# Query latents with channels on the partitions, and a different order of weight loads in a two-layer decoder trunk

## The edit

The query latents are computed with channels on the partitions, in three products of 64 columns instead of one of 384. Their squares are summed by products with ones, and the root and the gain are applied by ScalarE and VectorE on 64 columns; the three turns and the three scalings of ScalarE are gone. The sum of x's squares is taken after the last chunk and not after the seventh, with one more product. Eight warm-up products run at the start instead of three, and the two between the layers have 128 columns instead of 256. The gains are loaded from ScalarE's queue. SyncE loads all of `pw1`, nine slabs before the gathers and seven after the gather before the last has landed. The second layer's keys are loaded behind the eighth slab of `w_q1` instead of behind the first of `pw2`.

```diff
-PW1_EARLY = 8
-POOL_SLABS = 4
+PW1_EARLY = 9
...
-            sp.dma_start(gains[:, :], t["gains"]).then_inc(S("in_gains"), 16)
...
-                if n == first["pw1"] + PW1_EARLY + POOL_SLABS:
+                if n == first["pw1"] + PW1_EARLY:
                     g = GROUPS * STEPS[0] - 2
                     sp.wait_ge(S(f"uv_landed{g % UV}"), 16 * (g // UV + 1))
-                if by_pool(n):
-                    continue
...
-                if n == first["pw2"]:
+                if n == first["w_q1"] + KC - 1:
                     sp.wait_ge(S("scored"), STEPS[0])
                     sp.dma_start(keys[:, :, :], t["keys1"]).then_inc(S("in_keys"), 16)
...
-                if layer == 0:
-                    n = first["pw1"] + PW1_EARLY
-                    pool.wait_ge(S("slab_used"), n + POOL_SLABS - RING)
-                    at = n % RING
-                    pool.dma_start(ring[:, at:at + POOL_SLABS, :], t["pw1"][PW1_EARLY:PW1_EARLY + POOL_SLABS].rearrange("k p c -> p k c")
-                                   ).then_inc(S("slabs_pooled"), 16)
...
-        def keep_warm(pe, n, where):
+        def keep_warm(pe, n, where, cols=256):
             for _ in range(n):
-                pe.matmul(bank[where][:, 0:256], ones[:, :], warm_rows[:, :], start=True, stop=True)
+                pe.matmul(bank[where][:, 0:cols], ones[:, :], warm_rows[:, 0:cols], start=True, stop=True)
...
-                keep_warm(pe, 1, 1)
+                keep_warm(pe, 1, 1, P)
...
-            keep_warm(pe, 1, 1)
+            keep_warm(pe, 1, 1, P)
...
-            keep_warm(pe, 3, 7)
+            keep_warm(pe, 8, 7)
...
-                pe.matmul(bank[2][0:SLOT, 0:QRANK], h_all[:, k, 0:SLOT], slab("w_in_lat", k)[:, 0:QRANK],
-                          start=k == 0, stop=k == KC - 1).then_inc(S("slab_used"), 1)
-                if k == 6:
+                for c in range(QCH):
+                    a = pe.matmul(bank[2][:, c * SLOT:(c + 1) * SLOT], slab("w_in_lat", k)[:, c * P:(c + 1) * P], h_all[:, k, 0:SLOT],
+                                  start=k == 0 and c == 0, stop=k == KC - 1 and c == QCH - 1)
+                a.then_inc(S("slab_used"), 1)
+                if k == KC - 1:
...
+                    a = pe.matmul(bank[7][:, 2 * SLOT:3 * SLOT], ones[:, :], x_sq_sum[:, 0:SLOT], start=True, stop=True)
                     a.then_inc(S("x_ssq"), 1)
...
             for k in range(GM_FIRST):
                 gated(k, "w_in_gm", k)
+                if k == 0:
+                    pe.wait_ge(S("ql_sq"), 1)
+                    for c in range(QCH):
+                        a = pe.matmul(bank[7][:, SLOT:2 * SLOT], ones[:, :], ql_sq[:, c * SLOT:(c + 1) * SLOT], start=c == 0, stop=c == QCH - 1)
+                    a.then_inc(S("x_ssq"), 1)
...
-            for c in range(QCH):
-                a = pe.transpose(bank[7][:, c * SLOT:(c + 1) * SLOT], ql_tok[0:SLOT, c * P:(c + 1) * P], ident[0:SLOT, 0:SLOT])
             a.then_inc(S("latT_t"), 1)
...
+            act.dma_start(gains[:, :], t["gains"]).then_inc(S("in_gains"), 16)
...
+            act.activation(ql_sq, bank[2][:, 0:QCH * SLOT], ACT.Square).then_inc(S("ql_sq"), 1)
...
-            act.activation(q_sq[0:SLOT, :, :], bank[2][0:SLOT, 0:QRANK].rearrange("p (a b) -> p a b", b=QK), ACT.Square,
-                           scale=x_r[0:SLOT, 2:3], accum_out=stat[0:SLOT, 14, 6:7]).then_inc(S("ql_sq"), 1)
...
-            act.wait_ge(S("ql_sq"), 1)
-            act.activation(stat[0:SLOT, 14, 7:8], stat[0:SLOT, 14, 6:7], ACT.Sqrt, bias=eps[0:SLOT, :], scale=1.0 / QRANK).then_inc(S("lat_std"), 1)
+            act.wait_ge(S("lat_scaled"), 2)
+            act.activation(ql_norm[:, 1, :], ql_norm[:, 0, :], ACT.Sqrt).then_inc(S("lat_std"), 1)
...
-            act.wait_ge(S("latT_t"), 1)
-            for c in range(QCH):
-                a = act.activation(lat_q[:, c, :], bank[7][:, c * SLOT:(c + 1) * SLOT], ACT.Copy, scale=lat_gain[:, c:c + 1])
-            a.then_inc(S("lat_q_n"), 1)
...
+            dve.wait_ge(S("x_ssq"), 2)
+            chain(dve.tensor_scalar(ql_norm[:, 1, :], bank[7][:, 2 * SLOT:3 * SLOT], EPS / D, EPS * EPS, ALU.mult, ALU.add))
             dve.wait_ge(S("lat_std"), 1)
             chain(dve.reciprocal(stat[:, 14, 4:6], stat[:, 14, 2:4]))
...
+            dve.scalar_tensor_tensor(out=ql_norm[:, 0, :], in0=bank[7][:, SLOT:2 * SLOT], scalar=1.0 / QRANK, in1=ql_norm[:, 1, :],
+                                     op0=ALU.mult, op1=ALU.add).then_inc(S("lat_scaled"), 1)
             dve.wait_ge(S("lat_std"), 2)
-            chain(dve.reciprocal(stat[0:SLOT, 14, 8:9], stat[0:SLOT, 14, 7:8]))
-            dve.tensor_scalar(ql_tok[0:SLOT, :], bank[2][0:SLOT, 0:QRANK], stat[0:SLOT, 14, 8:9], x_r[0:SLOT, 2:3],
-                              ALU.mult, ALU.mult).then_inc(S("lat_scaled"), 1)
+            chain(dve.reciprocal(ql_norm[:, 2, :], ql_norm[:, 1, :]))
+            for c in range(QCH):
+                a = dve.scalar_tensor_tensor(out=lat_q[:, c, :], in0=bank[2][:, c * SLOT:(c + 1) * SLOT], scalar=lat_gain[:, c:c + 1],
+                                             in1=ql_norm[:, 2, :], op0=ALU.mult, op1=ALU.mult)
+            a.then_inc(S("lat_q_n"), 1)
```

More of the change, by code:

```diff
@@ L245, in build @@
         kv_tok = part(NBLK, KVRANK)
-        ql_tok = part(QRANK)
+        ql_mem = part(2 * QCH * SLOT)
+        ql_sq, ql_norm = ql_mem[:, 0:QCH * SLOT], shaped(ql_mem[:, QCH * SLOT:2 * QCH * SLOT], (3, SLOT))
         prob = x_all.rearrange("p a b -> p (a b)")[:, 0:MH // 2 * SEQ].rearrange("p (h k) -> p h k", k=SEQ)
@@ L311, in slab @@
             return ring[:, n % RING, 0:plan[n][2]]
-        def by_pool(n):
-            return 0 <= n - first["pw1"] - PW1_EARLY < POOL_SLABS
         def last_of(name):
@@ L493, in _ @@
                                                ALU.mult).then_inc(S("gate_spread"), 1)
-                if layer == 0:
-                    n = first["pw1"] + PW1_EARLY
-                    pool.wait_ge(S("slab_used"), n + POOL_SLABS - RING)
-                    at = n % RING
-                    pool.dma_start(ring[:, at:at + POOL_SLABS, :], t["pw1"][PW1_EARLY:PW1_EARLY + POOL_SLABS].rearrange("k p c -> p k c")
-                                   ).then_inc(S("slabs_pooled"), 16)
-        def slab_ready(pe, n):
[L504 to L507, removed]
-        def keep_warm(pe, n, where):
+        def slab_ready(pe, n):
+            pe.wait_ge(S(f"slab_landed{n % RING}"), 16 * (n // RING + 1))
+        def keep_warm(pe, n, where, cols=256):
             for _ in range(n):
-                pe.matmul(bank[where][:, 0:256], ones[:, :], warm_rows[:, :], start=True, stop=True)
+                pe.matmul(bank[where][:, 0:cols], ones[:, :], warm_rows[:, 0:cols], start=True, stop=True)
         def pe_ssq(pe, g, slots):
@@ L745, in _ @@
                 for blk in range(NBLK):
-                    pe.transpose(bank[6][:, c * SEQ + blk * P:c * SEQ + (blk + 1) * P], kv_tok[:, blk, c * P:(c + 1) * P], ident[:, :])
-            for c in range(QCH):
-                a = pe.transpose(bank[7][:, c * SLOT:(c + 1) * SLOT], ql_tok[0:SLOT, c * P:(c + 1) * P], ident[0:SLOT, 0:SLOT])
+                    a = pe.transpose(bank[6][:, c * SEQ + blk * P:c * SEQ + (blk + 1) * P], kv_tok[:, blk, c * P:(c + 1) * P], ident[:, :])
             a.then_inc(S("latT_t"), 1)
@@ L1353, in _ @@
             for blk in range(NBLK):
-                dve.tensor_scalar(kv_tok[:, blk, :], bank[blk][:, 0:KVRANK], stat[:, 14, 4 + blk:5 + blk], x_r[:, blk:blk + 1], ALU.mult, ALU.mult)
-            dve.wait_ge(S("lat_std"), 2)
-            chain(dve.reciprocal(stat[0:SLOT, 14, 8:9], stat[0:SLOT, 14, 7:8]))
-            dve.tensor_scalar(ql_tok[0:SLOT, :], bank[2][0:SLOT, 0:QRANK], stat[0:SLOT, 14, 8:9], x_r[0:SLOT, 2:3],
-                              ALU.mult, ALU.mult).then_inc(S("lat_scaled"), 1)
+                a = dve.tensor_scalar(kv_tok[:, blk, :], bank[blk][:, 0:KVRANK], stat[:, 14, 4 + blk:5 + blk], x_r[:, blk:blk + 1],
+                                      ALU.mult, ALU.mult)
+            a.then_inc(S("lat_scaled"), 1)
+            dve.scalar_tensor_tensor(out=ql_norm[:, 0, :], in0=bank[7][:, SLOT:2 * SLOT], scalar=1.0 / QRANK, in1=ql_norm[:, 1, :],
+                                     op0=ALU.mult, op1=ALU.add).then_inc(S("lat_scaled"), 1)
+            dve.wait_ge(S("lat_std"), 2)
+            chain(dve.reciprocal(ql_norm[:, 2, :], ql_norm[:, 1, :]))
[3 more added lines that the diff above has]
+            a.then_inc(S("lat_q_n"), 1)
             dve.wait_ge(S("latT_t"), 1)
```

## What the kernel has to compute

```python
for layer in range(2):
    h = rms_norm(x, mix_norm[layer])
    if layer == 0:      # gMLP heads and latent attention, side by side
        z = h @ w_in    # u, v, q_lat (384), kv_lat (256), k_pe (32)
        a = chunked_spatial_gating(u, v, ...)
        q = rms_norm(q_lat, q_lat_gain) @ w_uq
        kv = rms_norm(kv_lat, kv_lat_gain) @ w_ukv
        ...             # norm of q and k, rope, causal softmax attention
        x = x + concat(a, b) @ w_out
    else:               # conformer convolution
        a, g = split(h @ w_pw1 + b_pw1)
        z = causal_conv31(a * sigmoid(g)) + b_dw
        x = x + silu(rms_norm(z, norm_gain)) @ w_pw2 + b_pw2
    h = rms_norm(x, ffn_norm[layer])        # PEER: 8 heads, 16 experts each
    s = (h @ w_q[layer]) against sub_keys[layer]     # top 16 of 2 x 128 keys, then of their sums
    x = x + sum_k gate[k] * gelu(u[idx[k]] . h) * v[idx[k]]
```

## Baseline

| | before |
|---|---|
| median of 3 runs | 468.69 us (468.37 to 483.12) |
| profiled execution | 469.18 us, span of its slowest core 467.4 us |
| spans of the cores | 453.8 to 467.4 us |
| busy | PE 347.7, PEld 119.9, DVE 234.7, ACT 135.9, POOL 118.4 us |
| chain that ended last | DMA 42%, PE 32%, DVE 13%, ACT 8%, issue 5% |
| DMA | 145.94 MB, mean 312 GB/s |

### Profiler output for the unedited kernel

The page is one execution under the profiler, slowest core; times in us unless marked ns, Lnnn a source line. Parts: engine busy times, 40 slices in busy tenths (PEclk is TensorE's granted clock), DMA queues, the critical chain, the costliest instruction groups (busy, mean ns, idle before and its releaser), DMA issues.

```text
span 467.4 us, 5433 instructions; the slowest of 8 cores (453.8 to 467.4 us)
## 1 busy us (share of the span) xinstructions
PE 347.7 (74%) x1905; PEld 119.9 (26%) x1905; DVE 234.7 (50%) x607; ACT 135.9 (29%) x367; POOL 118.4 (25%) x180
## 2 busy tenths in 40 slices
PE   5999878677585778768876687699983487766665
PEld 2434443443110112111111111258731211111100
DVE  1733662834954684367543443238526297533443
ACT  2152561663421141112311111153551434111111
POOL 2401000070433423332332231006402443423300
PEclk9999999979989766675777767979996555655555
DMA  7999999879999999999999999999991999999993
GB/s 200 334 330 335 329 334 331 289 214 324 342 337 288 344 339 341 280 336 332 344 330 292 307 346 343 242 361 334 339 378 38 331 317 332 348 344 339 345 379 144
DMA packets 27404, 145.94 MB, mean 312 GB/s; under 512 B 3184, under 2 KB 3568, under 8 KB 15088
## 3 DMA queue, kind: packets, MB, share of 16 engines
q0 software_dynamic: 14128, 100.67, 65.4%
q1 hardware_dynamic: 13248, 44.92, 28.9%
HBM read 145.44 MB, written 0.13 MB: 311 GB/s over the span
## 4 chain that ended last, share of the span: by engine, by line
DMA 42%; PE 32%; DVE 13%; ACT 8%; issue 5%; POOL 0%; SPq 0%; DVEq 0%; POOLq 0%; ACTq 0%
DMA sb_arena<-uv,sb_idx 40%; PE wide L534 10%; PE bank L646 6%; DVE sb_junk L1247 6%; PE bank L710 2%; PE wide L629 2%; PE bank L712 1%; DMA sb_ring<-w_in 1%; PE wide L557 1%; PE bank L512 1%; ACT sb_wv L1002 1%; PE bank L727 1%; ACT L921 1%; ACT sb_acts L995 1%; PE bank L766 1%
## 5 line engine op out<-in xcount | busy, mean ns | idle before, releaser
L1247 DVE SCALAR_TENSOR_TENSOR sb_junk<-wide,sb_arena 128x1024 bf16<-128x1024 f32 x96 | 117.6, 1225 | 142.6 <-DMA sb_arena<-uv,sb_idx 108.4
L646 PE MATMUL bank<-sb_arena,sb_wv 128*64 128x512 f32 (+1 forms) x512 | 128.7, 727 | 77.3 <-ACT sb_wv L1002 76.9
L482 POOL DMA_INDIRECT sb_arena<-uv,sb_idx x96 | 92.0, 958 | 257.2 <-PE bank L646 167.3
L629 PE MATMUL wide<-sb_stack,sb_sel 96*128 96x512 bf16 x192 | 81.2, 519 | 6.3 <-issue 6.3
L995 ACT ACTIVATE sb_acts<-sb_dots 128x1 f32<-128x1 f32 x96 | 19.4, 202 | 204.3 <-DVE sb_junk L1247 204.3
L646 PEld LDWEIGHTS bank<-sb_arena,sb_wv 128*64 128x64 f32 (+1 forms) x512 | 22.0, 153 | 145.6 <-ACT sb_wv L1002 144.0
L534 PE MATMUL wide<-sb_ring,sb_h_win 128*64 128x128 f32 (+2 forms) x512 | 43.0, 351 | 4.9 <-ACT sb_stack L942 2.3
L629 PEld LDWEIGHTS wide<-sb_stack,sb_sel 96*128 96x128 bf16 x192 | 12.6, 107 | 98.1 <-issue 83.8
L534 PEld LDWEIGHTS wide<-sb_ring,sb_h_win 128*64 128x64 f32 (+1 forms) x512 | 27.5, 137 | 15.7 <-issue 3.2
L1002 ACT ACTIVATE sb_wv<-sb_gate_w,sb_acts 128x4 f32<-128x4 f32 x96 | 28.5, 297 | 3.2
L371 POOL TENSOR_TENSOR sb_arena<-sb_arena,sb_consts 128x992 f32<-128x992 f32 x4 | 8.7, 2167 | 38.0 <-DVEq L1488 38.0
(11 more groups left out here) (258 smaller groups left out, 340.0 us busy)
## 6 DMA issues: line engine op xcount, KB each, us to landing
sb_ring<-w_q SPq DMA_DIRECT2D x32, 512.0 KB, 18.3
sb_ring<-pw SPq DMA_DIRECT2D x20, 512.0 KB, 15.8
sb_ring<-w_in SPq DMA_DIRECT2D x8, 512.0 KB, 15.5
sb_ring<-w_out SPq DMA_DIRECT2D x8, 512.0 KB, 20.6
sb_ring<-w_in SPq DMA_DIRECT2D x8, 336.0 KB, 8.2
sb_keys<-keys SPq DMA_DIRECT2D x2, 1024.0 KB, 17.9
sb_ring<-pw POOLq DMA_DIRECT2D x1, 2048.0 KB, 29.9
sb_arena<-uv,sb_idx POOLq DMA_INDIRECT x96, 20.3
```

Source lines behind the costliest of these rows:

```text
L482: pool.indirect_dma_start(uv[n % UV][0:r, :], None, t[f"uv{layer}"], bass.IndirectOffsetOnAxis(ap=idx[0:r, sg, q:q + 1], axis=0)).then_inc ...
L629: a = pe.matmul(wide[n % 2][:, cols], sel[layer][:, col * P:(col + 1) * P], stack[which][:, cols], start=True, stop=True)
L646: a = pe.matmul(bank[0][tile * slots:(tile + 1) * slots, 0:width], wv[:, n % WV, at:at + slots], uv[n % UV][:, D + width * tile:D + width ...
L1247: dve.scalar_tensor_tensor(out=junk[:, :], in0=wide[n % 2][:, :], scalar=1.0, in1=uv[n % UV][:, 0:D], op0=ALU.mult, op1=ALU.mult, accum_ou ...
```

## A guess before measuring

TensorE was taken to bound the kernel up to the first gathers, then full DMA to layer 0's end. About 3 us from the front, 0.9 at the seam and up to 1 from later keys summed to about 4.7: 464.0 us, range 460.0 to 468.5.

## On the chip

New time over old: 1.0044, so close to no change.

| | before | changed |
|---|---|---|
| median | 468.54 us (466.77 to 483.12, 19 runs) | 470.78 us (468.57 to 472.74, 19 runs) |
| ratio to before | | 1.0044, 95% interval 1.0025 to 1.0062 |
| profiled execution, span of the slowest core | 467.4 us | 468.1 us |
| spans of the cores | 453.8 to 467.4 us | 457.0 to 468.1 us |

The changed kernel is slower by 0.44%, about 2 us, where 4.7 us were to be gained. The ratios in this document leave disturbed runs out, and each is taken against runs of the kernel before on the same chip. The kernel before had medians from 465.88 to 473.76 us in the four sets of runs, so ratios are compared here, not medians.

What follows compares the result with a forecast made beforehand.

Steps and rivals of the forecast that it cites:

- Its rival: Strongest way to the other side: slabs contend with first and last gathers, TensorE's clock stays lower; about 473 us, no chance given.
- Some 3 us shorter at the front: Start up to the first gathers: warm-up about 1.8 us, latents' turn and scaling about 0.5 us, gains perhaps 0.4 us.
- DMA can use it, about 3 us arrive: From 84 to 96 us DMA had 3.6 us idle, so about 3 us reach the end of layer 0's gathers.
- 0.9 us at the seam: Between the layers, two warm-up products of two 430 ns passes each are halved, saving 0.9 us.
- Later keys, up to 1 us: Second layer: loading its keys later lets its first query weights land sooner, gaining up to 1 us.
- The rival of the lower clock: Shorter warm-up products leave TensorE at the lower clock for all of pw1; with contending slabs about 473 us, no chance given.

## Review

### Why the prediction was wrong

The main cause is the new order of the loads of `pw1`. With that alone changed, the kernel took 468.89 us against 465.88 us, ratio 1.0069 (1.0040 to 1.0097). On another chip the changed kernel took 476.96 us, ratio 1.0049 (1.0023 to 1.0075), and with the old loads and the old place of the keys put back 472.41 us, ratio 0.9978 (0.9952 to 1.0004); the late keys alone measured 1.0022 (0.9995 to 1.0048). SyncE may load the rest of `pw1` only once all of layer 0's gather before the last has landed. Before, a 2 MB load stood in GpSimd's queue behind the last gather, and the engines that were done with the gathers went on to it. Without it they have nothing: from 290 to 300 us the DMA share of the slowest core is 0.47 in the changed kernel and was 1.02. From there to the first scores of layer 1 the weights come no faster than DMA brings them, so that TensorE stands still for the second layer's query weights, 4.6 us in the mean of the eight cores where it was 2.7 us. With the load put back in GpSimd's queue, and all else as in the changed kernel, the share is 1.00, the wait 1.5 us and the ratio 1.0002 (0.9971 to 1.0034). That the order of the loads is the loss is shown; that the idle DMA time is all of it is not, as the last paragraph of this part says.

Point by point:

- **The step that failed is the one that was not made.** The prediction followed the gained time to the end of the gathers and added the later steps, and its sum has no term for taking the 2 MB load out of GpSimd's queue, which puts it at nothing without a reason. The new loads cost 0.69%, 3.2 us. Its rival named slabs that contend with the first and last gathers; what the windows show is the reverse, engines with nothing to do. The row to ask was the wait of SyncE in the trace before (us in total, times, longest):

```profile
SPq L399 <- DMA sb_arena<-uv,sb_idx: 215.5, 1, 215.5
```

  Whatever waits for the last byte of a transfer can start nothing in its drain, which is some 7 us here.
- **"Some 3 us shorter at the front":** nearly so. The warm-up products removed the slow first chunk, as forecast. Three short products were as long as one long product, 0.78 against 0.79 us, as forecast too, but that was luck: by the row that the prediction named, six weight loads of 219 ns are 1.3 us. The first gather is issued 2.3 us earlier on average (90.5 against 92.8 us). The chain of waits up to there now runs through the landing of x, at 16.6 us, and VectorE, and no longer through TensorE. A part was lost to a new wait of 1.5 us on the slowest core, 0.4 to 1.9 us over the eight: TensorE needs ScalarE's squares of the query latents, ScalarE's program waits for the reciprocal of x's root mean square ahead of them, and VectorE has that behind the angles of the rotary keys. The squares do not use the reciprocal, so moving them ahead of that wait should remove most of it; no run tried. The angles were slow as well: two of their passes took 0.90 and 1.80 us where others of the same form took 0.19, both during GpSimd's conversion of `sel`, from 22.00 to 24.89 us. The end of VectorE's work in the changed kernel:

```profile
25.92 0.19 DVE L1322 TENSOR_SCALAR sb_arena<-sb_arena 128x48 f32<-128x48 f32 x1
26.14 0.19 DVE L1324 TENSOR_SCALAR sb_arena<-sb_arena 128x48 f32<-128x48 f32 x1
26.24 0.17 DVE L1332 RECIPROCAL sb_stat<-sb_stat 128x4 f32<-128x4 f32 x1
```

  and ScalarE's, whose root is done at 24.75 us and whose squares start at 26.45 us:

```profile
24.48 0.27 ACT L1007 ACTIVATE sb_stat<-wide,sb_eps 128x4 f32<-128x4 f32 x1
26.45 0.33 ACT L1011 ACTIVATE sb_arena<-bank 128x192 f32<-128x192 f32 x1 [1.70 <-DVE sb_stat L1332]
```

- **"DMA can use it, about 3 us arrive":** mis-sized. The prediction took the share of 0.70 from 84 to 96 us for room that the gathers would fill. The 3.6 us of idle DMA time were those of the slowest core; over the eight cores that share was 0.70 to 0.97. And the ninth slab of `pw1` that is now loaded ahead of the gathers, 512 KB, takes 1.6 us of it at the 327 GB/s of that window. The last dot product of layer 0 ends 1.5 us earlier in the middle of the cores (299.2 against 300.7 us). With the new start alone, and loads and keys as before, the ratio was 0.9978 (0.9952 to 1.0004), about 1 us and not 3.
- **"0.9 us at the seam", between the layers, from halved warm-up products:** 0.2 us. The step from the last dot product to the first copied block of `pw1` went from 7.6 to 7.4 us. In the changed kernel the chain of waits there runs through the norm and not through the warm-up products:

```profile
304.29 0.77 DVE sb_h_win L1275 x2
305.08 0.61 ACT sb_sq_win L1076
305.71 1.06 DVE sb_sq_sum L1129
```

- **"Later keys, up to 1 us":** nothing. Side by side on one chip, the changed kernel had ratio 1.0027 with the keys late and 1.0034 with them early. The same bytes have to be there for the first scores in either order, and the wait only goes from one block of the query products to the next: the first block took 7.1 us with the keys early and 5.4 us with them late, the second 15.8 and 17.4 us.
- **The rival of the lower clock did not come.** From 300 to 312 us the granted clock was 1.00, the 2.4 GHz level, on the slowest core of the changed kernel, and the step from the first to the last block of `pw1` was 15.1 us in both.

What stays open: with the seven slabs released two gathers earlier, the idle time and the wait were both gone, and the ratio was still 1.0034 (1.0010 to 1.0059). With the keys alone put back into the changed kernel the gap was open, and one set of runs gave 1.0000 (0.9981 to 1.0020), another 1.0034 (1.0003 to 1.0066). And the time from the first gather to the first scores, in the mean of the eight cores and one execution of each kernel, does not say the same on every chip: on one it is 251.1 and 252.0 us with the gap open and 251.3 and 251.4 us with it filled, as the gathers are done some 2 us sooner with it open, while on another it is 259.2 us open and 252.2 and 254.3 us filled. So the idle time is the plainest trace of the new order, but how much of the 3 us it makes, and whether GpSimd's queue gives something besides, the runs do not say.

### What to carry to other kernels

A load that waits on the landing of another load can leave the DMA engines empty while that one drains, here 21 to 60% idle over 10 us; where DMA sets the time, try to have something queued behind it, without a wait, and measure what that takes from the transfers in front, which in the traces of one chip was some 2 us. When a change takes a transfer out of a queue, look at what the engines would have done in its place, in the window where it ran, before adding up what the change saves elsewhere. And read an idle share on all cores, not on the slowest alone, before a gain is paid out of it.

### What the runs showed of the hardware

- The drain of the gathers is long: in the changed kernel on the slowest core the rate fell from 410 GB/s at 291 us to nothing at 299 us, and the gather that SyncE waits for landed 24.7 us after its issue.
- Six passes with 128x128 weights and 64 columns took 0.78 us, two with 128x64 weights and 384 columns 0.79 us. That is 0.13 us for a short pass with its weight load, while the mean 128x128 weight load of the key products was 219 ns in the kernel before. The mean duration of a load, taken by itself, is no price for one more load.
- The slow first chunk does not show in the granted clock: it is 1.00, the 2.4 GHz level, from 0 to 12 us in the kernel before, where after 2.9 us of warm-up products and 2.7 us of waiting the first chunk's key products took 2.26 us and later ones 1.17 us. In the changed kernel, after 5.5 us of warm-up products with no pause behind them, they took 1.13 us, at the same clock.
- The kernel before had medians of 465.88, 468.54, 468.91 and 473.76 us in the four sets of runs, a spread of 1.7%, more than any effect of this study. The changed kernel with the keys early had ratio 1.0000 (0.9981 to 1.0020) in one set and 1.0034 (1.0003 to 1.0066) in another, so one set of runs does not settle a difference of 0.3%.
